# The sums of squares of the norms: from GpSimd to VectorE, and the first norm's squares into the first unit

**Profile.** The page is one execution under the profiler, slowest core; times in us unless marked ns, Lnnn a source line. Parts: engine busy times, 40 slices in busy tenths (PEclk is TensorE's granted clock), DMA queues, the critical chain, the costliest instruction groups (busy, mean ns, idle before and its releaser), DMA issues.

```text
span 3258.3 us, 54928 instructions
## 1 busy us (share of the span) xinstructions
PE 3122.3 (96%) x20829; PEld 3064.7 (94%) x20829; DVE 1711.3 (53%) x2135; ACT 1151.3 (35%) x1376; POOL 135.7 (4%) x115
## 2 busy tenths in 40 slices
PE   6999999889999999999989999997999999999997
PEld 5899999689999999999989999986999999999997
DVE  5574467665434444444455745586644444444444
ACT  4333443233333333233323435422332333332333
POOL 4000000010000000000010000000100000000001
PEclk8999999799999999999999999997999999999999
DMA  6444443145455454454434544522454544544542
GB/s 201 125 146 126 143 143 113 57 123 146 150 150 148 148 149 149 150 150 149 130 109 131 153 143 126 155 89 64 128 151 150 149 148 148 149 150 149 150 141 79
DMA packets 233884, 444.64 MB, mean 136 GB/s; under 512 B 23073, under 2 KB 23521, under 8 KB 233425
## 3 DMA queue, kind: packets, MB, share of 16 engines
q1 hardware_dynamic: 228320, 426.37, 43.5%
q0 software_dynamic: 5424, 16.43, 1.6%
HBM read 430.94 MB, written 12.85 MB: 136 GB/s over the span
## 4 chain that ended last, share of the span: by engine, by line
PE 63%; issue 28%; DVE 5%; DVEq 1%; ACT 1%; POOLq 1%; DMA 0%; ACTq 0%; SPq 0%
PE G L682 19%; PE G L683 19%; PE G L684 19%; DVE raw_parts L1344 2%; PE M L719 1%; PE M L957 1%; PE M L851 1%; PE M L905 1%; ACT X L1043 1%; POOLq L528 0%; PE M L959 0%; DVEq L1372 0%; DVE xT L1504 0%; PE M L796 0%; PE M L777 0%
## 5 line engine op out<-in xcount | busy, mean ns | idle before, releaser
L1344 DVE TENSOR_TENSOR raw_parts<-raw,whi 128x1024 fp32r<-128x1024 f32 (+1 forms) x816 | 1013.3, 1258 | 884.5 <-ACT whi L1078 866.8
L1078 ACT ACTIVATE whi<-raw 128x1024 fp32r<-128x1024 f32 (+1 forms) x816 | 850.2, 1045 | 1469.5 <-PE G L684 1429.4
L682 PE MATMUL G<-X_parts,whi 128*128 128x320 f32 x3840 | 1200.2, 313 | 37.7 <-DVE raw_parts L1344 35.9
L684 PE MATMUL G<-X_parts,raw_parts 128*128 128x320 f32 x3840 | 1189.0, 310 | 0.0
L683 PE MATMUL G<-X_parts,whi 128*128 128x320 f32 x3840 | 1188.8, 310 | 0.0
L682 PE MATMUL G<-U_parts,whi 128*128 128x320 f32 x2560 | 805.1, 314 | 40.8 <-DVE raw_parts L1344 27.5
L683 PE MATMUL G<-U_parts,whi 128*128 128x320 f32 x2560 | 799.4, 312 | 0.0
L684 PE MATMUL G<-U_parts,raw_parts 128*128 128x320 f32 x2560 | 799.0, 312 | 0.0
L682 PEld LDWEIGHTS G<-X_parts,whi 128*128 128x128 f32 x3840 | 723.2, 188 | 44.6 <-issue 31.8
L683 PEld LDWEIGHTS G<-X_parts,whi 128*128 128x128 f32 x3840 | 723.3, 188 | 0.4
L684 PEld LDWEIGHTS G<-X_parts,raw_parts 128*128 128x128 f32 x3840 | 723.0, 188 | 0.0
(11 more groups left out here) (270 smaller groups left out, 1354.5 us busy)
## 6 DMA issues: line engine op xcount, KB each, us to landing
raw<-in_w_up SPq DMA_DIRECT2D x256, 512.0 KB, 3.7
raw<-in_w_down SPq DMA_DIRECT2D x256, 512.0 KB, 3.6
raw<-in_w_in SPq DMA_DIRECT2D x224, 512.0 KB, 3.6
raw<-in_w_out SPq DMA_DIRECT2D x64, 512.0 KB, 3.6
U<-in_x_prompt SPq DMA_DIRECT2D x2, 1024.0 KB, 7.4
out_y_prompt<-U SPq DMA_DIRECT2D x8, 256.0 KB, 2.6
bias_ext<-XC POOLq DMA_DIRECT2D x2, 768.0 KB, 5.0
raw<-in_w_in SPq DMA_DIRECT2D x16, 80.0 KB, 2.0
```

The costliest lines, as they stand in the source:

```text
L682: pe.matmul(out, hi, xh, start=(i == 0 and k == 0), stop=False)
L684: mm = pe.matmul(out, lo, xh, start=False, stop=(c == part[1] - 1 and k == KC - 1))
L1078: act.activation(whi[:, c % 4, :, cols], raw[:, c, :, cols], ACT.Copy).then_inc(high_done.sem, 1)
L1344: dve.tensor_tensor(wlo[:, c, :, cols], raw[:, c, :, cols], whi[:, c % 4, :, cols].bitcast(F32), ALU.subtract)\
```

**Timings so far.**

| | before |
|---|---|
| time, median of 3 runs | 3264.46 us (3262.42 to 3264.53) |
| span of the profiled execution, first to last instruction | 3258.3 us |
| TensorE matmul busy | 3122.3 us (96%), mean granted clock 0.978 |
| VectorE busy | 1711.3 us (53%) |
| ScalarE busy | 1151.3 us (35%) |
| GpSimd busy | 135.7 us (4%) |
| GpSimd adds to SS4 (L527) | 16, together 62.7 us, 2.88 to 4.17 us each |
| VectorE's splits of weights (L1344) | 816, mean 1258 ns |
| VectorE, split of an operand group, second operation (L1373) at 668.39 us | 1.49 us |
| one chunk of TensorE at full clock | about 3.5 us |

**Computes.**

```python
def rms_norm(x, w):
    x32 = x.astype(jnp.float32)
    y = x32 * lax.rsqrt(jnp.mean(x32 * x32, axis=-1, keepdims=True) + EPS)
    return y.astype(x.dtype) * w

# each of DEPTH = 2 layers, D_MODEL = 2048, 256 + 64 tokens:
    h = rms_norm(x, norm1)
    proj = jnp.einsum('btd,de->bte', h, w_in)
    ...
    x = x + jnp.einsum('bte,ed->btd', mix, w_out)
    u = jax.nn.relu(jnp.einsum('btd,df->btf', rms_norm(x, norm2), w_up))
    x = x + jnp.einsum('btf,fd->btd', jnp.square(u), w_down)
# behind the last layer: y = rms_norm(x, final_norm)
```

**Change tried.** ScalarE's first square of each norm is written to SS4 itself, so that nothing is cleared; the other three go to TB and VectorE adds them, each behind one of its weight splits. The first norm's four squares are made in slots 2 to 5 of the layer's first unit, no longer at the end of the layer before, and the three adds stand in slots 4 to 6. The second norm's squares stay in the output projection, its last add stands in the first MLP unit behind chunk 3. TensorE's sum over the partitions comes behind slot 6 of the unit, not slot 5, for both norms. For the last norm, squares and adds follow the last unit. GpSimd has no part in it.

```diff
--- before.py
+++ after.py
@@ -341,8 +341,8 @@
     x_mid = Count(nc, "x_mid_ready", 4)
     u_ready = Count(nc, "u_ready", 4 * QUARTERS)
     res_new = Count(nc, "residual_new", 8, first=1)
-    sq_done = Count(nc, "squares_done", 8, first=4)
-    ss_done = Count(nc, "sums_done", 8, first=4)
+    sq_done = Count(nc, "squares_done", 8)
+    ss_done = Count(nc, "sums_done", 6)
     std_done = Count(nc, "std_done", 2)
     relu_new = Count(nc, "relu_new", 8 * QUARTERS)
     usq_new = Count(nc, "usq_new", 8 * QUARTERS)
@@ -517,38 +517,7 @@
         pool.memset(eps[:], EPS).then_inc(ones_set, 1)
         pool.memset(TOKS[:], 0.0).then_inc(ones_set, 1)
         pool.memset(ACS[:], 0.0).then_inc(ones_set, 1)
-        pool.memset(SS4[:], 0.0)
-        pool.drain()
-        sq = TB[:, 0:BLKS * TOK].rearrange("p (b t) -> p b t", b=BLKS)
-
-        def add_squares(l, k):
-
-            pool.wait_ge(sq_done.sem, sq_done.at(l, k + 1))
-            pool.tensor_tensor(SS4[:], SS4[:], sq, ALU.add).then_inc(ss_done.sem, 1)
-            pool.drain()
-
-        def clear_sums(l, k):
-
-            pool.wait_ge(std_done.sem, std_done.at(l, k + 1))
-            apart(pool)
-            pool.memset(SS4[:], 0.0)
-            pool.drain()
-
-
         pool.wait_ge(prm_ready.sem, 1)
-        for j in range(3):
-            x4 = xT[:, 4 * j:4 * j + 4, :]
-            if j == 0:
-                pool.tensor_tensor(SS4[:], x4, x4, ALU.mult).then_inc(ss_done.sem, 1)
-                pool.drain()
-                continue
-            pool.tensor_tensor(sq, x4, x4, ALU.mult)
-            pool.drain()
-            pool.tensor_tensor(SS4[:], SS4[:], sq, ALU.add).then_inc(ss_done.sem, 1)
-            pool.drain()
-        pool.wait_ge(sq_done.sem, 4)
-        pool.tensor_tensor(SS4[:], SS4[:], sq, ALU.add).then_inc(ss_done.sem, 1)
-
 
         lead = P - 1
         ext = XC[:, :, :].rearrange("p k t -> p (k t)")[:, 0:DEPTH * HEADS * EXT].rearrange("p (i h e) -> p i h e", i=DEPTH, h=HEADS)
@@ -636,14 +605,6 @@
                 apart(pool)
                 pool.dma_start(to[ds(l, 1), 0].rearrange("a (k h) p n -> (h p) (a k) n", h=2),
                                SO.rearrange("p (k n) -> p k n", n=P)).then_inc(so_out.sem, 16)
-
-            pool.wait_ge(lrow_out.sem, lrow_out.at(l, 2))
-            clear_sums(l, 0)
-            for j in range(4):
-                add_squares(l, j)
-            clear_sums(l, 1)
-            for j in range(4):
-                add_squares(l, 4 + j)
 
             pool.wait_ge(kidx_out.sem, kidx_out.at(l, 2))
             pool.wait_ge(lrow_out.sem, lrow_out.at(l, 2))
@@ -704,7 +665,7 @@
                 mm.then_inc(chunk_used.sem, 1)
 
         def sum_squares(l, k, key):
-            pe.wait_ge(ss_done.sem, ss_done.at(l, 4 * k) if k else ss_done.at(l, 0))
+            pe.wait_ge(ss_done.sem, ss_done.at(l, 3 * k + 3))
             free_bank(pe, l, key)
             for b in range(BLKS):
                 mm = pe.matmul(mb(key)[:, 0:TOK], ones[:], SS4[:, b, :], start=(b == 0), stop=(b == BLKS - 1))
@@ -742,7 +703,7 @@
 
         with pe.Fori(0, DEPTH) as l:
             def early(slot):
-                if slot == 5:
+                if slot == 6:
                     sum_squares(l, 0, "ssq0")
 
             def attention(i, X_):
@@ -998,7 +959,7 @@
             def mlp(q, opnd, ready, ready_k, between=None):
                 unit(l, q, opnd, ready, ready_k, reads=q + MORE, between=between)
 
-            mlp(Q_MLP, X_parts, x_mid, 0, between=lambda slot: slot == CHUNKS * Q_MLP + 5 and sum_squares(l, 1, "ssq1"))
+            mlp(Q_MLP, X_parts, x_mid, 0, between=lambda slot: slot == CHUNKS * Q_MLP + 6 and sum_squares(l, 1, "ssq1"))
             with pe.Fori(Q_MLP + 1, Q_MLP + N_UP) as q:
                 mlp(q, X_parts, x_mid, 0)
             with pe.Fori(0, N_UP) as j:
@@ -1023,7 +984,7 @@
                 mm.then_inc(fin_full, 1)
                 k += 1
             if i == 0:
-                pe.wait_ge(ss_done.sem, ss_done.at(DEPTH, 0))
+                pe.wait_ge(ss_done.sem, ss_done.at(DEPTH, 3))
                 for t, (o, n) in enumerate(TILES):
                     for b in range(BLKS):
                         mm = pe.matmul(M[0:n, 3, t:t + 1], SS4[:, b, o:o + n], ones[:, 0:1], start=(b == 0), stop=(b == BLKS - 1))
@@ -1036,6 +997,8 @@
 
             return flat.rearrange("p (b t) -> p b t", b=4)[:, :, 0:n]
 
+        sq4 = TB[:, 0:BLKS * TOK].rearrange("p (b t) -> p b t", b=BLKS)
+
         def weigh(j, what):
 
             for b in range(BLKS):
@@ -1043,9 +1006,11 @@
                 ins = act.activation(X[:, 1, kt, :], xT[:, kt, :], ACT.Copy, scale=pcol(what, kt))
             ins.then_inc(weighed.sem, 1)
 
-        def square(j):
-            act.activation(TB[:, 0:BLKS * TOK].rearrange("p (b t) -> p b t", b=BLKS), xT[:, 4 * j:4 * j + 4, :], ACT.Square)\
-                .then_inc(sq_done.sem, 1)
+        def square(l, k, j):
+
+            if j >= 2:
+                act.wait_ge(ss_done.sem, ss_done.at(l, 3 * k + j - 1))
+            act.activation(SS4[:] if j == 0 else sq4, xT[:, 4 * j:4 * j + 4, :], ACT.Square).then_inc(sq_done.sem, 1)
 
         def make_std(l, k, key):
             filled(act, l, key)
@@ -1066,7 +1031,6 @@
         for j in range(3):
             weigh(j, "next")
         act.wait_ge(ones_set, 4)
-        act.sem_inc(sq_done.sem, 3)
         act.sem_inc(layer_a.sem, 1)
 
         def high_part(l, q, c):
@@ -1086,8 +1050,6 @@
 
             act.wait_ge(res_new.sem, res_new.at(l, 0))
             weigh(3, "next")
-            act.wait_ge(ss_done.sem, ss_done.at(l, -1))
-            square(3)
 
             def mixers():
                 yield due["prm"]
@@ -1257,6 +1219,8 @@
 
                 if slot + 1 < SLOTS_AB + HALF:
                     high_part(l, (slot + 1) // CHUNKS, (slot + 1) % CHUNKS)
+                if 2 <= slot < 6:
+                    square(l, 0, slot - 2)
                 if slot == 7:
                     make_std(l, 0, "ssq0")
                 if c == 1 and kind == "xbc":
@@ -1282,8 +1246,9 @@
                     high_part(l, slot // CHUNKS, slot % CHUNKS)
                 act.wait_ge(res_new.sem, res_new.at(l, j + 1))
                 weigh(j, "mid")
-                act.wait_ge(ss_done.sem, ss_done.at(l, j))
-                square(j)
+                if j == 0:
+                    act.wait_ge(lrow_out.sem, lrow_out.at(l, 2))
+                square(l, 1, j)
 
             def square_relu(f, j):
                 for p_ in range(2):
@@ -1311,13 +1276,13 @@
                 if j < 3:
                     act.wait_ge(res_new.sem, res_new.at(l, 4 + j + 1))
                     weigh(j, "next")
-                    act.wait_ge(ss_done.sem, ss_done.at(l, 4 + j))
-                    square(j)
             act.drain().then_inc(layer_a.sem, 1)
+        for j in range(2):
+            square(DEPTH, 0, j)
         act.wait_ge(res_new.sem, res_new.at(DEPTH, 0))
         weigh(3, "next")
-        act.wait_ge(ss_done.sem, ss_done.at(DEPTH, -1))
-        square(3)
+        for j in range(2, 4):
+            square(DEPTH, 0, j)
 
         k = 0
         for i in range(4):
@@ -1372,6 +1337,13 @@
             dve.drain()
             return dve.tensor_tensor(parts[:, 1, tiles, :], full[:, 1, tiles, :],
                                      parts[:, 0, tiles, :].bitcast(F32), ALU.subtract)
+
+        def add_squares(l, k, j):
+
+            dve.wait_ge(sq_done.sem, sq_done.at(l, 4 * k + j + 1))
+            dve.tensor_tensor(SS4[:], SS4[:], TB[:, 0:BLKS * TOK].rearrange("p (b t) -> p b t", b=BLKS), ALU.add)\
+                .then_inc(ss_done.sem, 1)
+            dve.drain()
 
         def make_rstd(l, k):
             dve.wait_ge(std_done.sem, std_done.at(l, k + 1))
@@ -1795,6 +1767,8 @@
 
                     dve.wait_ge(weighed.sem, weighed.at(l, 0))
                     split_operand(X, X_parts, slice(12, 16)).then_inc(x_in.sem, 1)
+                if 4 <= slot < 7:
+                    add_squares(l, 0, slot - 3)
                 if q == 1 and c == 0:
                     dve.wait_ge(consts_in, 16 * 4)
                     dve.wait_ge(ones_set, 4)
@@ -1824,6 +1798,8 @@
                 start = SLOTS_AB + HALF * j
                 for slot in range(max(start + 2, SLOTS_AB + HALF), start + HALF + 2):
                     split_chunk(l, slot // CHUNKS, slot % CHUNKS)
+                    if j > 1 and slot == start + 3:
+                        add_squares(l, 1, j - 1)
                 add_residual(Q_OUT + N_OUT + j, j, start + HALF)
                 new_operand(l, j, j, x_mid)
 
@@ -1846,7 +1822,9 @@
                 ins.then_inc(u_ready.sem, 1)
 
 
-            chunks(l, Q_MLP, 2, CHUNKS)
+            chunks(l, Q_MLP, 2, 4)
+            add_squares(l, 1, 3)
+            chunks(l, Q_MLP, 4, CHUNKS)
             next_unit(l, Q_MLP)
             make_rstd(l, 1)
             up_unit(l, Q_MLP, 0, 0)
@@ -1877,7 +1855,10 @@
 
 
         for j in range(4):
```

(5 more changed lines are left out.)

**Forecast.** The prediction took TensorE (96% busy) to bound the kernel, so only its waits count: 38 + 12 + 1.5 - 11 - 3 - 2 = 35 us gained, 3264.5 - 35 = 3229 us, range 3217 to 3242 us.

**After the run.** New time over old: 0.9869, so faster.

The changed kernel takes 3220.35 us (median of 4 runs, 3212.58 to 3223.49) where the kernel before takes 3264.49 us (3262.42 to 3264.69): a ratio of 0.9869, 95% interval 0.9857 to 0.988, so it is 1.3% faster. Its profiled execution took 3222.02 us, 1.5 us more than its span. The spans differ by 3258.3 - 3220.5 = 37.8 us.

The account below looks back on a forecast made before the run.

Parts of the forecast that it names:

- GpSimd slows VectorE: Output projection: GpSimd's 3.96 us add makes VectorE's split behind it need some 3.7 us, not 1.23; TensorE waits 2.23 us.
- The waits of TensorE behind the adds, 14 of 2.3 us, go: 32 us: Four waits a layer in the output projection and three in the last down projection vanish, 32 us in all.
- TensorE starts 12 us earlier: At the start, without GpSimd's squares and adds overlapping VectorE's operand splits, TensorE starts at 26.4 us instead of 38.47 us.
- The wait at the layer boundary falls by 1.5 us: At the layer boundary the change gives 1.5 us.
- TensorE's sum over the partitions, one chunk (3.5 us) later, costs 2.8 us at each of four norms: At four norms the later sum keeps TensorE's next unit waiting about 2.8 us for its first bank: 11 us lost.
- The chain of squares and adds at the end loses 2 us: At the end a serial ScalarE and VectorE chain replaces one GpSimd add: 2 us lost.
- The clock, 6 us gained behind the waits and 3 lost at the norms: Half clock of some 3.5 us behind about four waits goes, 1.5 us each; new norm waits may cost 3 us.

**Why the prediction was right, and what it mis-sized.**

I forecast a gain of 35 us, 3229 us (3217 to 3242); 3220.35 us was measured, a gain of 44 us. The main cause is the one forecast: GpSimd's squares and adds held up VectorE's operations, and through them TensorE; without them 32 us of TensorE's waits and 12 us at the start are gone.

- *GpSimd slows VectorE.* Right. With GpSimd's squares and adds cut to one column of each block in the kernel before (the sums of squares are left out by this, while ScalarE's work and all waits stay), all 14 waits went and the kernel took 3197.92 us against 3262.17. With such work put back at the start and in the output projection of the kernel after, it took 3242.31 us and eight waits came back. The mechanism was only called slowing in the prediction; the traces show turns. Before, VectorE's operand split that began at 668.39 us, ahead of GpSimd's add (668.71), took its usual 1.49 us; the weight split behind it took 3.95 us (I had worked out 3.7) and ended 1.1 us after the add's end at 672.67 us:

```profile
669.80 3.95 DVE L1344 TENSOR_TENSOR raw_parts<-raw,whi 128x1024 fp32r<-128x1024 f32 x1
```

The Trainium skill, page "SBUF — State Buffer", section "SBUF: two separate sides", calls the port pair of the two engines an exclusive lock: who starts first has it "for the whole instruction". These rows agree, and so does the kernel after with the same GpSimd work put back as instructions of a quarter of the length: 3221.2 us in one run, in which TensorE no longer waited for weight splits in the output projection. The same page's section "Who interferes with whom" says that a VectorE instruction with two SBUF inputs meets only GpSimd instructions that read SBUF. The splits and GpSimd's operations here are of these kinds, and no run shows a GpSimd instruction that only writes beside such a split. But operations with one input were held up here as well, which the prediction didn't name: a cast at the start took 3.51 us beside a GpSimd add and 0.82 us after the change, and the copy at the end 3.50 us and 0.83 us.
- *The waits of TensorE behind the adds, 14 of 2.3 us, go: 32 us.* Right: its waits for weight splits were 63.4 us before; less 23.1 at the start and 8.35 at the layer boundary they leave 32 us, and after the change none of it.
- *TensorE starts 12 us earlier.* Right: the first matmul of the first unit moved from 38.47 to 26.45 us. *The wait at the layer boundary falls by 1.5 us.* Right: from 8.35 to 6.70 us.
- *TensorE's sum over the partitions, one chunk (3.5 us) later, costs 2.8 us at each of four norms.* Right: 2.65 to 2.7 us each, and TensorE's waits for the read-outs were 11.2 us together against 0.6 before. With the sum alone put back one chunk earlier they were 0.6 us again and the time fell to 3206.4 us.
- *The chain of squares and adds at the end loses 2 us.* Right: from the last residual's addition to the end 3258.3 - 3231.86 = 26.4 us before, 3220.5 - 3192.22 = 28.3 us after.
- *The clock, 6 us gained behind the waits and 3 lost at the norms.* Here lies the mis-sized term, 3 us net. In the profiled executions TensorE's busy time fell by 1.7 us, but the profiled one of before was a quick one: an execution lies 1.6 us above its span, so it took about 3259.9 us, 4.6 us under the median of 3264.49. That, with 1.7 us by which the profiled one of after lies above its median, makes 37.8 + 4.6 + 1.7 = 44.1 us. Idle time fell by 36.1 us, 3.6 us more than the 32.5 us of my terms for waits (small waits that I had left out: the mixer's operand splits from 13.3 to 12.0 us, and others); the remaining 1.7 + 4.6 + 1.7 = 8 us stand against the 3 us that I had for the clock. Not all of it is clock. A half unit of the output projection with such a wait kept TensorE busy for 14.34 us, the same 98 matmuls without it for 14.08 us, both at a granted clock of 1.00: each wait cost 0.26 us beside its idle time, which the prediction put at nothing. For 14 waits that is an estimated 3.6 us, of which the four new waits at the norms take back about 1 us if they cost as much. Some 5 us are left for the clock. The clocks go the same way, though they don't prove the size: seven executions of the kernel before, timed with the experiments, had a mean granted clock of 0.976 to 0.978, the four of the changed kernel 0.978 to 0.982, and among these the fastest (3212.58 us) had 0.982 and the slowest (3223.49 us) 0.978.

The clock isn't set by the change alone. Two stretches that hold the second half of the mixers, in layers one and two, for the kernel before (us, busy time of TensorE, its weight loads, VectorE, ScalarE, GpSimd, then the granted clock):

```profile
523.00:663.00 140.00, 120.80 (x678) 106.93 (x677) 101.30 (x200) 37.10 (x54) 4.05 (x5) 0.88 0.21 66
2124.00:2264.00 140.00, 120.83 (x678) 106.98 (x677) 101.41 (x199) 37.10 (x54) 4.05 (x5) 0.88 0.21 66
```

and the same work after:

```profile
516.20:659.40 143.20, 124.52 (x678) 109.79 (x676) 101.49 (x200) 37.08 (x54) 2.90 (x4) 0.85 0.20 64
2105.20:2240.80 135.60, 117.43 (x669) 103.46 (x668) 100.66 (x198) 36.21 (x53) 2.86 (x4) 0.90 0.22 68
```

All that the change takes from these stretches is one GpSimd clearing of 1.2 us; the first stretch is 3.2 us longer at clock 0.85 and the second 4.4 us shorter at 0.90 (its stretch has a few records of matmuls less, 669 for 678). TensorE has many gaps in this stretch, and how much of it runs at half clock differs between two layers of one execution. Why stays open. The changed kernel's executions lie up to 11 us apart; that this stretch makes the difference is likely by its size, but not shown.

**What to carry to other kernels.**

A GpSimd instruction that is long and off the critical path can hold up a VectorE operation on SBUF that comes while it runs, here splits and adds with two inputs and also casts and copies with one; look in the timeline for a VectorE operation that is longer than its like and ends one normal length after a GpSimd one. Give such work to another engine, or cut it into short instructions: beside an add of 3.4 us a stretch of four chunks took TensorE 1.9 us longer, and beside the same add in quarters 0.28 us. And when a step is moved to make room for slower helpers, read the slack of the chain behind it first: a sum moved by one chunk of 3.5 us against a slack of 0.18 us cost 11 us of waits beside a gain of 44 us in all, and nothing needed the move.

**What the runs showed of the hardware that I had not expected.**

- Turn-taking works both ways: four GpSimd instructions of 128x320 took 7.01 us beside VectorE's stream, one of 128x1280 took 3.36 us, yet the kernel took 3221.2 us (one run), 0.9874 of the kernel before, where the kernel without them takes 0.9869 of it.
- Waits that are gone give more than their length: with GpSimd's squares and adds cut to one column of each block TensorE idled 52.2 us less, and its busy time fell by another 10.9 us at a mean clock of 0.982 against 0.978. At full clock each wait cost 0.26 us of busy time beside its 2.23 us of idle time.
- The same kernel's executions spread over 11 us (3212.58 to 3223.49 us), going with mean granted clocks of 0.982 to 0.978, while the kernel before spread over some 3 us.
